# Gate and up projections by seven half-width products a pair, with weight sums kept in DRAM

## What was changed

Gate and up of one feature tile are taken together as a 2 x 2 block of weights (gate and up, by the two halves of the 1024 input features), and the normed activations as a 2 x 2 block of halves (features by tokens). For 20 of the 22 pairs of tiles the product of the two blocks is made from seven products of half size (Winograd's form of Strassen's scheme) in place of eight; the first two pairs are plain, in halves. A product takes 4 x 3 matmuls of 256 columns (256 or 288 in the last block). The products are gathered in PSUM banks to which later products are added; in between, ScalarE copies a bank out, or VectorE adds it to another. The seven products of one pair stand two slots apart, and a new pair begins every seven slots.

Four of the seven weight operands are sums. GpSimd makes them in the first block, and they are stored in DRAM; the later blocks load the three raw quarters and the four sums of each pair. Every block splits all seven weight operands into high and low (ScalarE, VectorE), half a step's size each. The gain moves from the weights to the activations, and the sums of activations are made once per block by VectorE.

```diff
+N1 = T // 2
+HW = KH * P
+PLAIN = 2
+NP = FT - PLAIN
+A11, A12, A21, A22 = RAWS = (0, 0), (0, 1), (1, 0), (1, 1)
+CHAIN = (1, 2, 6, 5, 7, 3, 4)
+LAST_SLOT = 7 * (NP - 1) + 2 * (len(CHAIN) - 1)
...
+POS = {e: n for n, e in enumerate(SEQ_PE)}
+NQ = len(SEQ_PE)
+UNITS_W = [(j, quarter) for j in range(PLAIN) for quarter in RAWS] + [ji for ji in SLOTS if ji]
+UNIT = {e: m for m, e in enumerate(UNITS_W)}
+NU = len(UNITS_W)
+IN_SLOT = {1: A11, 2: A12, 4: A22, 7: A21}
+IN_SLOT_0 = {**IN_SLOT, 6: A11, 3: A12}
+SUMS = (5, 7, 6, 3)
+PRE = 4
+SLOT_AHEAD = 8
+WR = 8
+AHEAD = 5
+OPS = (1, 2, 0, 3, 6, 5, 4, 7)
+WIDE = (0, 3, 5, 6, 7)
+LAST_OF_SLOT = {A11: 6, A12: 3, A21: 7, A22: 4}
+COPY_AT = {"one": 0, "both": 4, "part": 6}
+OUT_AT = {"gate1": 2, "up2": 8, "gate2": 10, "f1": 12, "f2": 13}
+SILU_AT = {"gate1": 5, "gate2": 12}
+
...
+        def ring_place(m):
+
+            return (m - PRE) % WR // 2, slice(m % 2 * HW, m % 2 * HW + HW)
+
+        def product_hi(m):
+
+            if m < PRE:
+                return pre_hi[:, m, :]
+            p, half = ring_place(m)
+            return w_hi[:, (S_F - 4 + p) % HI, half]
+
+        def product_lo(m):
+
+            if m < PRE:
+                return pre_lo[:, m, :]
+            p, half = ring_place(m)
+            return w_lo[:, (S_F - 5 + p) % LO, half]
+
+        def product_sum(m):
...
+        def low_place_free(eng, b, m):
+
+            if m < PRE:
+                pre_free(eng, b)
+            elif m < PRE + WR:
+                s = S_F - 5 + ring_place(m)[0]
+                eng.wait_ge(w_used, G(b, s) + 1)
+                if b == 0:
+                    eng.wait_ge(lo_out[s % LO], 16 * (s // LO + 1))
+            else:
+                unit_used(eng, b, m - WR)
+
...
+        def source(b, m):
+
+            j, i = UNITS_W[m]
+            if slot_of(b, m) is not None:
+                return raw_of(j, slot_of(b, m))
+            return product_sum(m) if b else s1_sum[:]
+
+            def load_quarters(b, j, quarters):
+
+                for quarter in quarters:
+                    k = 4 * (j % 2) + RAWS.index(quarter)
+                    if j < PLAIN:
+                        sp.wait_ge(pv_done, U0[b] + units(b))
+                        sp.wait_ge(o_out, U0[b] // 2 + outputs(b))
+                        if not ext(b):
+                            sp.wait_ge(hist_ok, b + 1)
+                        if k >= 6:
+                            sp.wait_ge(w_used, G(b, S_F - 1) + 1)
+                            if b == 0:
+                                sp.wait_ge(lo_out[(S_F - 1) % LO], 16 * ((S_F - 1) // LO + 1))
+                    elif j < 2 * PLAIN:
+                        sp.wait_ge(wl_ok, NU * b + UNIT[j - 2, quarter] + 1)
+                    else:
+                        i = LAST_OF_SLOT[quarter] if b == 0 else {q: i for i, q in IN_SLOT.items()}[quarter]
+                        sp.wait_ge(wl_ok, NU * b + UNIT[j - 2, i] + 1)
+                        if b == 0 and i in SUMS:
+                            sum_stored(sp, j - 2, i)
+                        if b == 0 and quarter == A11:
+                            sp.wait_ge(ws_ok, len(SUMS) * (j - 2 - PLAIN + 1))
+                    matrix, half = quarter
+                    if j >= PLAIN and b and quarter == A21:
+                        src = sum_dram[j - PLAIN, SUMS.index(7)]
+                    else:
+                        src = w_stream[S_F + 2 * j + matrix, :, half * HW:(half + 1) * HW]
+                    sp.dma_start(raw[k][:], src).then_inc(rawq_in[k], 16)
+
+            def load_unit(b, m, in_slot):
+
+                if m >= NU or (slot_of(b, m) is not None) != in_slot:
+                    return
+                j, i = UNITS_W[m]
+                if in_slot:
+                    load_quarters(b, j, (slot_of(b, m),))
+                    return
+                low_place_free(sp, b, m)
+                n = SUMS.index(i)
+                sp.dma_start(product_sum(m), sum_dram[j - PLAIN, n]).then_inc(sum_moved[j % 2][n], 16)
+
+            def pair_weights(b):
+
+                if b == 0:
+                    for j in range(PLAIN, FT):
+                        load_quarters(b, j, (A11, A21, A12, A22))
+                    return
+                if b == 1:
+                    for j in range(FT - 2, FT):
+                        for i in SUMS:
+                            sum_stored(sp, j, i)
+                first = PLAIN * 4
+                for m in range(first, first + SLOT_AHEAD):
+                    load_unit(b, m, True)
+                for m in range(first, NU):
+                    load_unit(b, m + SLOT_AHEAD, True)
+                    load_unit(b, m, False)
+
...
+            def summed_weights(j, i):
+
+                a11, a12, a21, a22 = (raw_of(j, quarter) for quarter in RAWS)
+                before = len(SUMS) * (j - PLAIN) + SUMS.index(i)
+                if i == 5:
+                    raw_landed(pool, 0, j, A21)
+                    raw_landed(pool, 0, j, A22)
+                    if j > PLAIN:
+                        pool.wait_ge(wl_ok, UNIT[j - 1, 5] + 1)
+                        sum_stored(pool, j - 1, 5)
+                    out, one, other, op = s1_sum[:], a21, a22, ALU.add
+                elif i == 7:
+                    raw_landed(pool, 0, j, A11)
+                    pool.wait_ge(ws_ok, before)
+                    out, one, other, op = a21, a11, a21, ALU.subtract
+                elif i == 6:
+                    pool.wait_ge(wl_ok, UNIT[j, 1] + 1)
+                    pool.wait_ge(ws_ok, before)
+                    out, one, other, op = a11, s1_sum[:], a11, ALU.subtract
+                else:
+                    pool.wait_ge(wl_ok, UNIT[j, 2] + 1)
+                    pool.wait_ge(ws_ok, before)
+                    out, one, other, op = a12, a12, a11, ALU.subtract
+                nc.gpsimd.tensor_tensor(out, one, other, op).then_inc(ws_ok, 1)
...
-            def first_ffn_steps(b, parts):
-
-                for (c0, n, off, col), ready, turn_after in parts:
-                    pe.wait_ge(hlo_ok, norm_tile(b, ready, 1) + 1)
-                    for s in range(S_F, S_F + half_steps(b)):
-                        g, k0 = G(b, s), zbank(b, s)
-                        weights(g)
-                        out = PS[:, k0 + off, col:col + n]
-                        for k in range(KT):
-                            hi, lo = (w[:, g % n, k * P:(k + 1) * P] for w, n in ((w_hi, HI), (w_lo, LO)))
-                            for w, x, first, stop in ((hi, h_hi, True, False), (hi, h_lo, False, False),
-                                                      (lo, h_hi, False, True)):
-                                last = nc.tensor.matmul(out, w, x[:, k, c0:c0 + n],
-                                                        start=first and k == 0, stop=stop and k == KT - 1)
-                        if ready == tiles(b) - 1:
-                            last.then_inc(w_used, 1)
-                        for tt in turn_after.get(s - S_F, ()):
-                            transpose_tile(b, tt, 1)
+            def times_weights(b, out, m, x, first, again=False):
+
+                hi, lo = product_hi(m), product_lo(m)
+                x_hi, x_lo = op_hi[ext(b)][x], op_lo[ext(b)][x]
+                for k in range(KH):
+                    part_k = slice(k * P, k * P + P)
+                    for w, o, start, stop in ((hi, x_hi, True, False), (hi, x_lo, False, False),
+                                              (lo, x_hi, False, True)):
+                        last = nc.tensor.matmul(out, w[:, part_k], o[:, k, :], start=start and first and k == 0,
+                                                stop=stop and k == KH - 1, skip_group_check=again)
+                return last
+
...
+            def product(b, j, i):
+
+                m, n, bank, pair_n = UNIT[j, i], width(b, i), bank_of(j, i), j - PLAIN
+                pe.wait_ge(wl_ok, NU * b + m + 1)
+                if j == PLAIN:
+                    op_made(b, i)
+                if i in (1, 2, 5) and pair_n < (4 if i == 1 else 2):
+                    half_read(pe, b, bank)
+                elif i == 1:
+                    out_made(pe, b, j - 4, "f1")
+                elif i == 2:
+                    out_made(pe, b, j - 2, "gate1")
+                elif i == 5:
+                    out_made(pe, b, j - 2, "gate2")
+                elif i == 6:
+                    copy_made(pe, b, j, "one")
+                elif i == 7:
+                    copy_made(pe, b, j, "both")
+                elif i == 3:
+                    copy_made(pe, b, j, "part")
+                else:
+                    out_made(pe, b, j, "up2")
+                times_weights(b, PS[:, bank, 0:n], m, i, i in (1, 2, 5), i not in (1, 2, 5)).then_inc(m_used, 1)
+
+            def gate_and_up(b):
+
+                half_product(b, *HALVES[0][0])
+                transpose_tile(b, 2, 1)
+                half_product(b, *HALVES[0][1])
+                if ext(b):
```

(127 more changed lines are left out.)

## The program it belongs to

```python
D_MODEL = 1024; SEQ = 2048; DEC_SEQ = 32
D_FF = ((8 * D_MODEL + 3 * 256 - 1) // (3 * 256)) * 256      # 2816
...
def rmsnorm(x, g):
    xf = x.astype(jnp.float32)
    y = xf * lax.rsqrt(jnp.mean(xf * xf, axis=-1, keepdims=True) + EPS)
    return (y * g.astype(jnp.float32)).astype(x.dtype)
...
    m = g[:, :, 0] * attn + g[:, :, 1] * conv
    x = x + rmsnorm(m @ w_out, g_post_mix)
    h = rmsnorm(x, g_pre_ffn)
    f = (jax.nn.silu(h @ w_ffn_gate) * (h @ w_ffn_up)) @ w_ffn_down
    return x + rmsnorm(f, g_post_ffn)
```

## Baseline

| | |
|---|---|
| median of 3 runs | 3062.07 us (3057.96 to 3067.12) |
| profiled execution | span 3065.1 us |
| PE busy | 3009.8 us (98%) |
| PE weight loads busy | 2580.6 us (84%) |
| DVE busy | 1544.2 us (50%) |
| ACT busy | 1075.2 us (35%) |
| POOL busy | 565.5 us (18%) |
| chain that ended last | PE 80% |
| HBM read, written | 478.05 MB, 139.33 MB |

### One profiled run, no edit

How to read it: one execution, slowest core, us unless ns; L and a number is a source line. 1 busy time by engine, 2 the same in 40 slices (tenths; PEclk the granted TensorE clock), 3 DMA queues, 4 the chain that set the end, 5 groups by cost and what they waited for, 6 DMA issues and landing times.

```text
span 3065.1 us, 42689 instructions
## 1 busy us (share of the span) xinstructions
PE 3009.8 (98%) x16799; PEld 2580.6 (84%) x16799; DVE 1544.2 (50%) x2780; ACT 1075.2 (35%) x1978; POOL 565.5 (18%) x579
## 2 busy tenths in 40 slices
PE   8989899999999999999999999999999999999998
PEld 7778788888788888888888888888899998899976
DVE  8997654454797730003498652002379765200023
ACT  5766442234355530003155532002235543300012
POOL 4950010000581000000085000000048300100001
PEclk9999999999999999999999999999999999999999
DMA  8866779898654455556655455556565534455553
GB/s 301 277 225 198 254 253 290 291 305 297 219 193 153 137 206 195 194 194 214 220 193 181 136 197 181 194 195 212 189 207 172 166 125 170 152 178 168 178 165 118
DMA packets 173303, 620.09 MB, mean 202 GB/s; under 512 B 20544, under 2 KB 23360, under 8 KB 172592
## 3 DMA queue, kind: packets, MB, share of 16 engines
q1 hardware_dynamic: 172144, 616.96, 59.4%
q10 hardware_dynamic: 960, 0.40, 0.0%
HBM read 478.05 MB, written 139.33 MB: 201 GB/s over the span
## 4 chain that ended last, share of the span: by engine, by line
PE 80%; DVE 3%; DMA 1%; ACT 1%; issue 1%; POOL 0%; SPq 0%; ACTq 0%; POOLq 0%; DVEq 0%
PE PS L942 54%; PE PS L1002 7%; PE PS L1004 7%; PE PS L1003 7%; PE PS L1148 1%; PE PS L976 1%; PE PS L1119 1%; DVE PS L1756 1%; PE PS L1104 1%; DMA out_y_prompt<-x 1%; PE PS L919 1%; DVE y L2116 0%; PE PS L1000 0%; PE PS L1001 0%; DMA u<-in_state 0%
## 5 line engine op out<-in xcount | busy, mean ns | idle before, releaser
L942 PE MATMUL PS<-h_hi,w_hi 128*128 128x512 f32 (+1 forms) x3320 | 1056.8, 351 | 13.6 <-DVE u L2051 6.0
L942 PE MATMUL PS<-h_lo,w_hi 128*128 128x512 f32 (+1 forms) x3320 | 1048.8, 349 | 0.0
L942 PE MATMUL PS<-h_hi,w_lo 128*128 128x512 f32 (+1 forms) x3320 | 1048.8, 349 | 0.0
L942 PEld LDWEIGHTS PS<-h_hi,w_hi 128*128 128x128 f32 x3320 | 587.4, 188 | 96.9 <-issue 18.2
L942 PEld LDWEIGHTS PS<-h_hi,w_lo 128*128 128x128 f32 x3320 | 587.3, 188 | 77.6
L942 PEld LDWEIGHTS PS<-h_lo,w_hi 128*128 128x128 f32 x3320 | 587.6, 188 | 77.1 <-issue 1.4
L840 POOL TENSOR_TENSOR y<-y,prod 128x512 f32<-128x512 f32 (+1 forms) x333 | 431.8, 1325 | 155.9 <-ACT prod L1437 143.0
L1756 DVE SCALAR_TENSOR_TENSOR PS<-u,dw,PS 128x512 f32<-128x512 f32 (+1 forms) x604 | 434.0, 764 | 7.0
L2202 DVE TENSOR_TENSOR f<-PS,tmp 128x512 f32<-128x512 f32 (+1 forms) x88 | 61.6, 700 | 743.4 <-PE PS L942 720.9
L1580 ACT ACTIVATE tmp<-PS 128x512 f32<-128x512 f32 (+1 forms) x88 | 53.3, 605 | 702.1 <-PE PS L942 680.3
L1002 PE MATMUL PS<-w_hi,f_hi 128*128 128x512 f32 x704 | 275.4, 391 | 0.7 <-ACT ostash_d L1394 0.7
(11 more groups left out here) (250 smaller groups left out, 3584.1 us busy)
## 6 DMA issues: line engine op xcount, KB each, us to landing
w_lo<-lo_dram SPq DMA_DIRECT2D x372, 512.0 KB, 4.5
w_hi<-hi_dram SPq DMA_DIRECT2D x372, 512.0 KB, 3.6
w_raw<-in_w_stream SPq DMA_DIRECT2D x124, 512.0 KB, 5.3
hi_dram<-w_hi SPq DMA_DIRECT2D x124, 512.0 KB, 6.0
lo_dram<-w_lo SPq DMA_DIRECT2D x124, 512.0 KB, 5.8
x<-in_x_prompt SPq DMA_DIRECT2D x4, 2048.0 KB, 11.7
xs<-in_x_prompt SPq DMA_DIRECT2D x12, 512.0 KB, 5.3
out_y_prompt<-x SPq DMA_DIRECT2D x3, 2048.0 KB, 11.1
```

The source lines that it names most:

```text
L942: last = nc.tensor.matmul(PS[:, k0 + off, col:col + n], w, x[:, k, c0:c0 + n], start=first and k == 0, stop=stop and k == KT - 1)
```

## Timing with the edit

Change in run time: -0.96%.

| | before | after |
|---|---|---|
| median | 3060.41 us (4 runs, 3057.96 to 3067.12) | 3032.73 us (4 runs, 3029.57 to 3036.36) |
| ratio | | 0.9904 (95% interval 0.9890 to 0.9919) |
| profiled span | 3065.1 us | 3031.1 us |
| PE busy | 3009.8 us (98%) | 2948.1 us (97%) |
| VectorE busy | 1544.2 us (50%) | 2022.9 us (67%) |

The change made the kernel faster by 28 us, where 50 had been forecast. Every time lies about 2 us above its span, so by its span the profiled execution of the kernel before was the slowest of its four runs (3067.12 us). The first view is from the page of the kernel after: groups (busy us, mean ns of one | idle before and what ended it), then a transfer (KB each, us to landing).

The account below looks back on a forecast made before the run. TensorE was taken to bound the gate and up stage, its matmuls following without a gap. 3062 us, less 76 saved, plus 28 charged for the start, last products and first block, was given as about 3012 us, range 2985 to 3048.

Parts of the forecast that it names:

- the count of matmuls: Gate and up stage: twenty pairs save 16 us in each of three blocks, 29 in the last; plain pairs take about 1.
- The price of a matmul: TensorE in gate and up: 0.417 ns a column plus 13 ns, about 0.120 us for 256 columns, 0.133 for 288.
- The steady state: Seven splits and five short reads a pair fit: about 6 us on ScalarE and 6.7 on VectorE, of 10.1.
- The forecast's way to a slower kernel: Reads between products hold PE 1 us a pair, first block takes 12 us a pair: about 3075 us; slower 0.08.
- The end of the stage: Last products of gate and up in each block depend on each other: 2 us a block charged.
- The first block's chain: First sum's single buffer chains split, store and three GpSimd sums, about 10 to 11 us a pair; 6 us charged.
- the size of the start: Start of gate and up: the gain as its own pass ahead of the split costs 3 to 4 us a block, 14 in all.
- The rival: Follow-ups' counter-theory: VectorE is behind by fixed work, so removed start waits return at later products; 3025 us or more; no chance given.

## Looking back

### Why the forecast held, and which term was too small

The main cause, outright: the seven products save what the count of matmuls says, about 76 us; some 36 us of it are lost where the gate and up stage begins in each block. There PE stands idle 31.3 us over the four blocks in the two waits for its first activation operands, where it had waited 7.3 us before, and its clock then falls to half, which costs about 12 us.

- **The price of a matmul was right.** The forecast put a matmul of 256 columns at 0.120 us, from the distances at 512 columns and in the last block. In the second block 138 products, 1656 matmuls, take 198.7 us without a gap: 0.120 us each. Each also loads its own weights; those records last 192 ns and overlap, and the price lies on the line through the matmuls of 272 (the mean of the last block) and 512 columns, so nothing shows that they set the pace. The Trainium skill, page "TensorE: Matmul & The Clock Gate", section "Back-to-back issue gap", gives columns / 2.4 + 2.5 ns for the gap of a matmul by itself at the faster clock, an estimate of 109 ns for 256 columns; this trace has 120 ns for these float32 matmuls, and decides.
- **The steady state fitted, as said.** VectorE was forecast busy 6.7 us of 10.1 a pair and ScalarE 6; they are busy 64% and 54% of the products' time in the second block. The forecast's way to a slower kernel, reads between products that hold PE by 1 us a pair, did not come: PE waits 1.8 us in all for the products of the first three blocks, 60 pairs.
- **The end of the stage cost next to nothing.** It had been charged 2 us a block, 8 in all. In the second block the down projection starts at 1370.24, 0.12 us after the start of the last product's last matmul. The one new wait in a down projection is 1.37 us, in the first block, for VectorE.
- **The first block's chain was about right.** There GpSimd makes four sums of weights for each pair, for which 6 us had been charged. Its 138 products take 202.8 us against 198.7 in the second block, 4.1 us more. The store of a sum lands in 2.2 us; the forecast had reasoned from 6.0 us for twice the size.
- **The step that failed is the size of the start.** It was charged 3 to 4 us a block, 14 in all, for one more pass ahead of the split; it cost about 36. The wait for the first operand, with that pass in it, is 3.59 us in the middle blocks, as charged, but 5.84 and 6.54 us in the first and the last. Two things were not seen. In VectorE's order the low part of the second operand stands behind the residual of the last token tile, which waits for GpSimd and ScalarE: a second wait of 3.27 to 3.48 us in three blocks and 1.73 us in the last. With that one step moved behind the operand the kernel took 3016.4 us in place of 3032.7. And PE's clock fell: behind the first wait of the second block it stands at 0.52 for 10.5 us, matmuls of 256 columns 0.213 us apart. That is the 1.2 GHz level. With PE kept busy in the waits by matmuls whose results are overwritten, the clock stayed at 1.00 and the kernel took 3020.4 us, though it waited for the operands as before. The same page of the Trainium skill says under "What's actually happening" that the slower clock is the state at rest and that activity lifts it; by these two runs the trace agrees. A smaller slip stands beside it: the forecast had PE losing under 3 us at this start before the change, from the row of one shape of matmul alone; all the waits there come to 7.3 us.
- **The rival fell, but for a remainder.** If VectorE's backlog had been fixed, waits removed at the start would have come back at later products. With both operands made first, weight splits and residual after them, the kernel took 3007.7 us; PE's waits further on in the stages rose from 1.8 to 4.2 us, against 18 us removed.

The sum, redone with what was measured: 76 us saved, less 24 us of added waits (31.3 - 7.3), 12 us of half clock and 4 us in the first block, gives 36. The four stages, from the last matmul of the output projection to the first of the down projection, take 1006.6 us in the trace before and 970.8 in the trace after: 35.8 us less. The rest of the program took 1.8 us longer in the trace after, so the profiled executions differ by 34.0. The medians differ by 27.7, for the profiled execution of the kernel before had a span of 3065.1 us at a median time of 3060.4; in its first 403 us its mean granted clock was 0.98, against 0.99 after. Where the 8 us between 36 and 28 lie, beyond this, the traces do not show.

So the forecast held by the width of its range, 2985 to 3048 us, and not by its sum: it had charged 28 us against the 76, where the traces show 40, and the median gained 8 us less than the stages did. The sum itself, 3062 - 76 + 28, makes 3014 and not 3012 us.

### What to carry to other kernels

A change that makes a stage shorter also changes what must be ready at its first instruction: follow the first operands back through the list of each engine that makes them, and look what stands ahead of them there, before charging the start with the length of the new pass alone. Put what the first product needs ahead of all that later ones need. Where PE stands idle some microseconds, look at the granted clock of the stretch behind it: in this kernel a third of the start's loss was not the wait but the matmuls that followed it.

### What the runs showed of the hardware that was not expected

At the start of the gate and up stage PE came out of a wait of 3.59 us at half clock and stayed there for 10 us, with a second wait of 3.48 us inside; with the waits filled by matmuls the clock stayed at 1.00; with the second wait removed the window of 6.7 us behind the first still showed 0.59, and with the first wait cut to 2.30 us the second block's clock stayed at 1.00, while the third's, behind the same wait, stood at 0.56 for 3.9 us, a difference that no run explains. Matmuls of 256 columns, each with a weight load of its own whose record lasts 192 ns, start every 0.120 us for 198 us on end.
